# Turning float32 activations and splitting them behind the turn, in the second half of a two-layer block on eight cores

## The chip, the cores and the metric

The kernel runs on the 8 cores of one Trainium2 chip. Every core runs the same program on its own 128 of the 1024 tokens (and on all keys before them), and reads all weights for itself. The metric is the time in microseconds of the slowest core; the lower the better.

## The reference

The reference computes a two-layer transformer on a 1024 x 1024 input in float32. Cut to what matters:

```
h = x
for layer in (0, 1):
    a = rms_norm(h, g[0])
    layer 0: y = concat(top-256 attention, stick-breaking attention) @ w_out_even   # 1024 -> 1024
    layer 1: u, v = split(gelu(a @ w_in_odd))                                       # 1024 -> 2 x 2048
             y = (u * (tril(w_s) @ layer_norm(v) + b)) @ w_out_odd                  # 2048 -> 1024
    h = h + rms_norm(y, g[1])
    gate, up = split(rms_norm(h, g[2]) @ w_ffn_in)                                  # 1024 -> 2 x 2816
    f = (silu(gate) * up) @ w_ffn_out                                               # 2816 -> 1024
    h = h + rms_norm(f, g[3])
```

## The kernel before, in words

**Split operands.** Every large product is made of three bf16 products. A float32 value x is split into high = bf16(x) and low = bf16(x - high); the product sums high*high, high*low and low*high (`mm_tokens`, L330 to L332). So both weights and activations must exist as pairs of bf16 halves.

**Weights.** They come in 102 groups of 128 x 2048 float32 (1 MB each) and one smaller one. SyncE loads a group into a stage buffer (`load`, L266) as soon as the group that used the buffer before is wholly split; there are four such buffers, a fifth from the first FFN on and eight from the second output projection on. ScalarE copies the high half into one of eight slots (`split_hi`, L291), after TensorE is done with the slot's last group (`w_used`); VectorE subtracts to get the low half (`split_lo`, L297); for 12 early groups GpSimd does that. `his(end)` and `los(end)` issue all these up to group `end` at the place of the program where they stand. Each engine works through its own program strictly in its order, so a splitting that stands behind a wait starts after the wait.

**Stages of the second half.** From about 216 us on: output projection of layer 0 (4 groups, `out_rows(0)`); a boundary; the first FFN (`ffn(0)`: 11 blocks of two groups and 24 matmuls each, `in_block`, then 11 groups of `out_rows(1)`); a boundary; the gated layer (16 groups in 8 blocks, the mixing matmuls of L930, then 8 groups of `out_rows(2)`); a boundary; the second FFN, as the first; the last boundary, which stores the output.

**A boundary** (`boundary(b)`, L1113 on ScalarE, L1398 on VectorE) turns the finished rows y in PSUM into the next input. ScalarE sums squares (L1121). VectorE multiplies by the gains (L1412, `ygg`), finds the root, and writes the next input `hg` in four quarters (L1431). Then come the quarters' splitting and turning, then weight splittings (`los`), then the residual (`yg` L1445, `h` L1448), then the next norm's root, further `los`, and after that the FFN's loop begins, whose first product `mult(0)` (L1462) needs the root. On ScalarE the FFN's `silu(0)` (L1148) needs it too.

**Turning before.** Activations have tokens in partitions; as the stationary operand they must be turned. Before the change each quarter goes: ScalarE writes the bf16 high half (L1080), VectorE the low half (L1378), TensorE turns two 128 x 128 pieces of each half (L816, four bf16 transposes), ScalarE copies all four from PSUM into `featT` (L1084). In the first block TensorE turns quarters 0 and 1 ahead of it, quarter 2 after 6 of its matmuls and quarter 3 after 12 (L862 to L864). In the output projection of layer 0 it turns quarter 3 between the second and the third group (L906). In the gated layer the same happens in four parts of 512 columns (L1171, L1517, L916, L1175). In the FFN the product `f` (L1462) is split to `f_part` (L1154 on ScalarE, L1469 on VectorE behind the block's `los`), turned after block n+2 (`turn_ff(n - 2)`, L877), and copied by VectorE (L1476).

**The clock.** TensorE runs `keep_warm` (14 float32 matmuls without use, L902) at each boundary.

Of the kernel before, what the change touches and what calls it, by code (L numbers as in the profile page):

```python
# [142 lines left out]
class Core:  # L143


    def __init__(self, nc, io):
        self.nc, self.io = nc, io

        def at(name, shape, dt, kb):
# [55 lines left out]
        self.hi_tok = at("hi_tok", [P, CW], BF16, 134)  # L205
        self.lo_tok = at("lo_tok", [P, CW], BF16, 122)
# [3 lines left out]
        self.f_part = [at(f"f_part{i}", [P, 2, FB], BF16, kb) for i, kb in enumerate((150, 151, 213))]  # L210
# [31 lines left out]
                 "scaled feat_hi feat_lo feat_turned feat_copied y_first y_squared gains_ready h_done h_squared rstd_ready hg_done "  # L242
                 "gated mult_done f_hi f_lo f_turned fT_copied gelu_done "
                 "rows_landed sw_landed sw_masked v_rstd v_normed sv_ready uv_done uv_hi uv_lo uv_turned uv_copied "
# [130 lines left out]
    def program(self):  # L375
# [20 lines left out]
        with nc.Block() as block:  # L396
# [143 lines left out]
            def _(pe):  # L540
# [265 lines left out]
                def turn_feat(s, i):  # L806

                    c = FEAT_ORDER[s][i]
                    pe.wait_ge(q["feat_lo"], QUARTERS * s + i + 1)
                    if i >= 2:  # L810
                        pe.wait_ge(q["feat_copied"], QUARTERS * s + i - 1)
                    elif s == 0:
                        pe.wait_ge(self.aT_lo[i], 2 * HEADS)
                    for part in range(2):
                        for k in range(2):
                            ins = pe.transpose(self.bank_bf(4 + i % 2)[:, (2 * part + k) * P:(2 * part + k + 1) * P],  # L816
                                               (self.hi_tok, self.lo_tok)[part][:, (2 * c + k) * P:(2 * c + k + 1) * P],
                                               self.ident_bf[:, :])
                    ins.then_inc(q["feat_turned"], 1)
# [30 lines left out]
                def feat_chunk(s, k, order):  # L850

                    if k % 2 == 0:
                        pe.wait_ge(q["feat_copied"], QUARTERS * s + k // 2 + 1)
# [16 lines left out]
                def ffn(layer, g0, s):  # L870
                    def turn_ff(n):
                        m = layer * NFB + n
                        pe.wait_ge(q["f_lo"], m + 1)
                        if n >= 2:
                            pe.wait_ge(q["fT_copied"], m - 1)
                        for i in range(4):
                            ins = pe.transpose(self.bank_bf(4 + n % 2)[:, i * P:(i + 1) * P],  # L877
                                               self.f_part[m % 3][:, i // 2, i % 2 * P:(i % 2 + 1) * P], self.ident_bf[:, :])
                        ins.then_inc(q["f_turned"], 1)

                    for n in range(NFB):
# [5 lines left out]
                        if n >= 2:  # L887
                            turn_ff(n - 2)
                    return lambda i: turn_ff({1: NFB - 2, 3: NFB - 1}[i]) if i in (1, 3) else None

                def ff_chunk(layer):
                    def chunk(k):
                        if k % 2 == 0:
                            pe.wait_ge(q["fT_copied"], layer * NFB + k // 2 + 1)
# [17 lines left out]
                def turn_uv(j):  # L912
                    pe.wait_ge(q["uv_lo"], j + 1)
                    for i, part in enumerate((self.hi_tok, self.lo_tok)):
                        for k in range(4):
                            ins = pe.transpose(self.bank_bf(j)[:, (4 * i + k) * P:(4 * i + k + 1) * P],  # L916
                                               part[:, (4 * j + k) * P:(4 * j + k + 1) * P], self.ident_bf[:, :])
# [18 lines left out]
                def uv_chunk(k):  # L936
                    if k % 4 == 0:
                        pe.wait_ge(q["uv_copied"], k // 4 + 1)
# [7 lines left out]
            def _(act):  # L946
# [131 lines left out]
                def feat_hi(s, c, src):  # L1078

                    act.activation(quarter(self.hi_tok, c), quarter(src, c), ACT.Copy).then_inc(q["feat_hi"], 1)  # L1080

                def feat_copy(s, i):
# [520 lines left out]
```

## Time and profile before

| | us |
|---|---|
| median of three runs | 542.9 |
| lowest and highest run | 541.87, 572.34 |
| the profiled execution's own time | 541.03 |
| its span, on core 6, the slowest | 539.3 |
| spans of the other seven cores | 530.2 to 535.8 |
| TensorE busy, of the span | 475.7 (88%) |
| VectorE busy | 452.5 (84%) |
| ScalarE busy | 334.1 (62%) |
| GpSimd busy | 116.8 (22%) |

All rows below are of core 6 in the profiled execution. Times are microseconds from the start of the core's span, unless ns is written. In a timeline row the first number is the start, the second how long the row's instructions took together, and a bracket at the end the idle time of the engine before them and who ended it. DVE is VectorE, ACT ScalarE, PE TensorE, POOL GpSimd. A matmul's row shows its whole passage (0.38 us for 512 columns), while the next one starts 0.215 us later at the full clock.

### The profile page before, as it was taken

Reading aid. Unit: us, or ns where it says so; the run is one execution under the profiler, and the core shown is the slowest. Engines: PE = TensorE matmul, PEld = TensorE weight load, DVE = VectorE, ACT = ScalarE, POOL = GpSimd, SP = SyncE. Lnnn points to the kernel's source line nnn. Section 1 sums busy time; section 2 is a strip of 40 time slices with the busy share of each in tenths; the row PEclk is TensorE's granted clock in tenths of the full one; section 3 lists DMA queues with packets and bytes.
Section 4 is the critical chain, followed back from the end, with each engine's and each line's share of the span. In section 5 each row is a group of like instructions: output and inputs, shape, how many; then the busy total and the mean of one; then the engine's idle time right before and its main releaser. Section 6 shows DMA issues by size and latency. Waiting matters only on the chain.

```text
span 539.3 us, 7361 instructions; the slowest of 8 cores (530.2 to 539.3 us)
## 1 busy us (share of the span) xinstructions
PE 475.7 (88%) x2853; PEld 247.1 (46%) x2900; DVE 452.5 (84%) x573; ACT 334.1 (62%) x355; POOL 116.8 (22%) x69
## 2 busy tenths in 40 slices
PE   4999999997989699978799998598975988999994
PEld 2534555843445366543344443343442443444441
DVE  2954999969788998877879978889999978999994
ACT  4843551554443679854658756578748566887951
POOL 4810595662232268103000000000004000000000
PEclk9968999999699989989799999899999989899998
DMA  8999264020220225884898999878969998899941
GB/s 219 338 264 280 93 230 157 2 88 1 79 78 1 78 78 179 300 306 156 200 371 302 335 346 346 323 242 283 339 259 329 348 345 278 280 325 332 362 176 39
DMA packets 19794, 122.53 MB, mean 227 GB/s; under 512 B 2480, under 2 KB 3632, under 8 KB 6320
## 3 DMA queue, kind: packets, MB, share of 16 engines
q1 hardware_dynamic: 19456, 121.54, 66.4%
q10 hardware_dynamic: 304, 0.53, 0.4%
q8 instruction: 23, 0.38, 0.3%
q14 instruction: 11, 0.09, 0.1%
HBM read 120.88 MB, written 0.52 MB: 225 GB/s over the span
## 4 chain that ended last, share of the span: by engine, by line
PE 44%; DVE 36%; DMA 7%; ACT 6%; issue 5%; SPq 0%; POOL 0%; ACTq 0%; DVEq 0%; POOLq 0%
DVE w_lo L297 17%; PE ps L332 6%; PE ps L330 6%; PE ps L331 6%; DMA w_stage<-weights 6%; ACT w_hi L291 4%; PE ps L338 3%; PE ps L339 3%; PE ps L337 2%; PE ps L637 2%; PE ps L736 2%; PE ps L709 2%; PE ps L617 2%; PE ps L613 2%; PE ps L615 2%
## 5 line engine op out<-in xcount | busy, mean ns | idle before, releaser
L297 DVE TENSOR_TENSOR w_lo<-w_stage,w_hi 128x2048 bf16<-128x2048 f32 (+1 forms) x91 | 206.8, 2306 | 20.1 <-ACT w_hi L291 20.0
L291 ACT ACTIVATE w_hi<-w_stage 128x2048 bf16<-128x2048 f32 (+1 forms) x101 | 187.7, 1891 | 19.7 <-DMA w_stage<-weights 18.4
L332 PE MATMUL ps<-w_hi,featT 128*128 128x512 bf16 x253 | 98.9, 391 | 0.4
L331 PE MATMUL ps<-w_lo,featT 128*128 128x512 bf16 x248 | 97.4, 393 | 2.1 <-issue 1.3
L330 PE MATMUL ps<-w_hi,featT 128*128 128x512 bf16 x248 | 97.3, 392 | 1.9 <-DVE w_lo L297 1.3
L297 POOL TENSOR_TENSOR w_lo<-w_stage,w_hi 128x2048 bf16<-128x2048 f32 x12 | 49.0, 4086 | 24.6 <-ACT w_hi L291 24.4
L523 POOL TENSOR_TENSOR gains<-gain,gain 128x1024 f32<-128x1024 f32 x3 | 7.1, 2362 | 183.4 <-DVE lo_tok L1517 157.2
L330 PEld LDWEIGHTS ps<-w_hi,featT 128*128 128x128 bf16 x256 | 25.6, 100 | 33.9 <-issue 4.8
L332 PEld LDWEIGHTS ps<-w_hi,featT 128*128 128x128 bf16 x256 | 25.8, 101 | 32.4 <-issue 3.9
L1264 DVE TENSOR_SCALAR_CACHE_REDUCE junk<-score,small 128x1024 bf16<-128x1024 f32 x31 | 39.6, 1278 | 1.0
L331 PEld LDWEIGHTS ps<-w_lo,featT 128*128 128x128 bf16 x256 | 25.7, 100 | 27.5 <-issue 2.4
L339 PE MATMUL ps<-xa,w_lo 128*128 128x128 bf16 (+1 forms) x128 | 35.4, 302 | 0.1
L338 PE MATMUL ps<-xa,w_hi 128*128 128x128 bf16 (+1 forms) x126 | 34.8, 302 | 0.7 <-issue 0.6
L330 PE MATMUL ps<-w_hi,ffT 128*128 128x512 bf16 x86 | 32.7, 380 | 2.2 <-DVE w_lo L297 1.8
L337 PE MATMUL ps<-xa,w_hi 128*128 128x128 bf16 (+1 forms) x124 | 33.6, 297 | 0.0
L332 PE MATMUL ps<-w_hi,ffT 128*128 128x512 bf16 x88 | 33.4, 379 | 0.2
L331 PE MATMUL ps<-w_lo,ffT 128*128 128x512 bf16 x84 | 31.8, 379 | 0.1
L1148 ACT ACTIVATE sg<-ps,small 128x256 f32<-128x256 f32 x22 | 10.4, 472 | 27.3 <-PE ps L332 22.7
L1332 DVE TENSOR_TENSOR aT<-ps,aT 128x512 bf16<-128x512 f32 x32 | 21.2, 685 | 6.9 <-ACT aT L1038 6.7
L1038 ACT ACTIVATE aT<-ps 128x512 bf16<-128x512 f32 x32 | 18.5, 593 | 13.7 <-PE ps L736 13.5
L736 PE MATMUL ps<-ident,cum 128*128 128x128 f32 x96 | 16.6, 304 | 8.3 <-POOL cum L487 4.3
L551 PE MATMUL ps<-xT,w_idx 128*128 128x512 f32 x32 | 17.5, 674 | 7.2 <-DMA xT<-xT 7.0
(206 smaller groups left out, 894.6 us busy)
## 6 DMA issues: line engine op xcount, KB each, us to landing
w_stage<-weights SPq DMA_DIRECT2D x102, 1024.0 KB, 9.3
xT<-xT SPq DMA_DIRECT2D x8, 512.0 KB, 10.5
gain<-gains SPq DMA_DIRECT2D x7, 512.0 KB, 10.5
w_idx<-w_idx SPq DMA_DIRECT2D x8, 194.0 KB, 9.7
sw<-spatial_w SPq DMA_DIRECT2D x1, 1024.0 KB, 9.2
v_gain<-v_rows SPq DMA_DIRECT2D x1, 1024.0 KB, 10.8
v_bias<-v_rows SPq DMA_DIRECT2D x1, 1024.0 KB, 12.4
vis<-hidden SPq DMA_DIRECT2D x1, 512.0 KB, 20.0
```

The source lines that it names most:

```text
L291: eng.activation(hi, src, ACT.Copy).then_inc(self.hi_done, 1)
L297: eng.tensor_tensor(self.w_lo[SLOT_OF[g]][:, a:b], self.stage[STAGE_OF[g]][:, a:b], self.w_hi[SLOT_OF[g]][:, a:b], ALU.subtract).then_inc( ...
L330: pe.matmul(out, x_hi, hi, start=first, stop=False)
L331: pe.matmul(out, x_hi, lo, start=False, stop=False)
L332: return pe.matmul(out, x_lo, hi, start=False, stop=last)
L337: pe.matmul(out, hi, x_hi, start=first, stop=False)
L338: pe.matmul(out, hi, x_lo, start=False, stop=False)
L339: return pe.matmul(out, lo, x_hi, start=False, stop=last)
L736: ins = pe.transpose(self.ps[:, bank, j * P:(j + 1) * P], src[:, (4 * c + j) * P:(4 * c + j + 1) * P], self.ident[:, :])
L1038: act.activation(self.aT[n % 2][:, 0, c * HALF:(c + 1) * HALF], self.ps[:, turn_bank(n, c), :], ACT.Copy).then_inc(self.aT_hi[c], 1)
L1264: link(dve, dve.tensor_scalar(self.junk16[:, :], self.score[:, :], self.thr_f, None, ALU.is_ge, ALU.add, accum_out=self.count))
L1332: dve.tensor_tensor(self.aT[n % 2][:, 1, half], self.ps[:, turn_bank(n, c), :], self.aT[n % 2][:, 0, half], ALU.subtract).then_inc(self.aT ...
```

## The change

It reverses the order of turning and splitting. TensorE turns the float32 values themselves (two float32 transposes for a quarter or an FFN block, four for a part of the gated layer, in place of four and eight bf16 ones). ScalarE then copies the turned values from PSUM as bf16: the high half. VectorE subtracts that from the values in PSUM: the low half. The buffers `hi_tok`, `lo_tok` and `f_part` and the copies behind the turn go away.

Four places of the order change with it. Each engine's `feat_hi` and `feat_lo` of a quarter now stand behind the turn of that quarter (on VectorE: `feat_lo(b + 1, c)` ahead of `next_in(2 + c)`). For the attention's output all four `feat_lo` stand ahead of `los`, and all four `feat_hi` ahead of `his`. In the FFN `turn_ff(n - 1)` stands behind block n, where `turn_ff(n - 2)` stood. In the gated layer two weight splittings and `uv(2)` stand ahead of `uv_lo(0)`.

```
 def turn_feat(s, i):                                   # TensorE
-    pe.wait_ge(q["feat_lo"], QUARTERS * s + i + 1)
+    if s:
+        pe.wait_ge(q["hg_done"], QUARTERS * (s - 1) + i + 1)
+    elif i < 2:
+        pe.wait_ge(q["ob_copied"], 1)
+        pe.wait_ge(self.aT_lo[i], 2 * HEADS)
+    else:
+        pe.wait_ge(q["scaled"], 4 * i - 4)
     if i >= 2:
-        pe.wait_ge(q["feat_copied"], QUARTERS * s + i - 1)
...
+        pe.wait_ge(q["feat_lo"], QUARTERS * s + i - 1)
+    for k in range(2):
+        ins = pe.transpose(self.ps[:, 4 + i % 2, k * P:(k + 1) * P],
+                           (self.hg if s else self.o_cat)[:, (2 * c + k) * P:(2 * c + k + 1) * P],
+                           self.ident[:, :])
...
 def turn_ff(n):                                        # TensorE
-    pe.wait_ge(q["f_lo"], m + 1)
+    pe.wait_ge(q["mult_done"], m + 1)
     if n >= 2:
-        pe.wait_ge(q["fT_copied"], m - 1)
+        pe.wait_ge(q["f_lo"], m - 1)
...
     in_block(g0, n, s, n % 4)
-    if n >= 2:
-        turn_ff(n - 2)
+    if n:
+        turn_ff(n - 1)
...
-                for j in (2, 3):                       # ScalarE, gated layer
-                    uv_hi(j)
+                uv_hi(0)
+                uv_hi(1)
                 for j in (2, 3):
                     self.his(act, G_GO + LEAD - 3 + j)
-                    uv_copy(j)
+                    uv_hi(j)
...
-                act.wait_ge(q["scaled"], HEADS)        # ScalarE, output projection of layer 0
-                feat_hi(0, 1, self.o_cat)
-                feat_copy(0, 2)
+                feat_hi(0, 2)
+                feat_hi(0, 3)
                 self.his(act, G_WO + 1 + AHEAD)
-                feat_copy(0, 3)
...
+                def feat_lo(s, i):                     # VectorE
                     dve.wait_ge(q["feat_hi"], QUARTERS * s + i + 1)
+                    part = self.featT[:, FEAT_ORDER[s][i], :, :]
+                    dve.tensor_tensor(part[:, 2:4, :].rearrange("p k n -> p (k n)"), self.ps[:, 4 + i % 2, 0:2 * P],
+                                      part[:, 0:2, :].rearrange("p k n -> p (k n)"), ALU.subtract).then_inc(q["feat_lo"], 1)
...
                     for c in range(QUARTERS):          # VectorE, boundary
+                        feat_lo(b + 1, c)
                         if c < 2:
                             next_in(2 + c)
-                        feat_lo(b + 1, c, self.hg)
                     self.los(dve, min(split + 3, after))
...
+                        if n:                          # VectorE, ffn
+                            f_lo(layer, n - 1)
                         self.los(dve, g0 + 2 * n + 2 + lead(layer, n))
...
-                feat_lo(0, 3, self.o_cat)              # VectorE, output projection of layer 0
+                for i in range(QUARTERS):
+                    feat_lo(0, i)
                 self.los(dve, G_WO + 2 + AHEAD)
...
                 uv(1)                                  # VectorE, gated layer
+                self.los(dve, G_GU + 6 + LEAD)
+                uv(2)
                 uv_lo(0)
                 uv_lo(1)
-                self.los(dve, G_GU + 6 + LEAD)
-                uv(2)
                 uv(3)
                 uv_lo(2)
                 uv_lo(3)
```

## Rows read from the trace of the kernel before

**Rows 1.** Busy time by stage, in order PE, PEld, DVE, ACT, POOL; clock, DMA share, GB/s.
```profile
312.00:340.00 28.00, 25.85 (x132) 12.80 (x132) 21.57 (x13) 18.28 (x14) 0.00 (x0) 1.00 1.00 348
...
460.00:532.00 72.00, 71.50 (x351) 33.11 (x355) 67.18 (x57) 51.98 (x44) 0.00 (x0) 0.99 0.77 269
```

**Rows 2.** Groups by line: name, shapes, count | busy us, mean ns.
```profile
L1332 DVE TENSOR_TENSOR aT<-ps,aT 128x512 bf16<-128x512 f32 x32 | 21.2, 685 | 6.9 <-ACT aT L1038 6.7
...
L1469 DVE TENSOR_TENSOR f_part<-f,f_part 128x256 bf16<-128x256 f32 x22 | 9.2, 420 | 0.5 <-ACT f_part L1154 0.5
...
L1476 DVE COPY ffT<-ps 128x512 bf16<-128x512 bf16 x22 | 9.2, 416 | 0.5 <-PE ps L877 0.5
...
L1517 DVE TENSOR_TENSOR lo_tok<-u,hi_tok 128x512 bf16<-128x512 f32 x4 | 2.7, 686 | 0.2
...
L1080 ACT ACTIVATE hi_tok<-o_cat 128x256 bf16<-128x256 f32 x4 | 1.6, 414 | 0.0
```

**Rows 3.** TensorE's timeline: float32 transposes in the attention, bf16 ones in the FFN.
```profile
148.35 0.60 PE L736 MATMUL ps<-ident,cum 128*128 128x128 f32 x4
...
148.78 0.38 PE L337 MATMUL ps<-xa,w_hi 128*128 128x512 bf16 x1
...
288.61 0.39 PE L877 MATMUL ps<-ident_bf,f_part 128*128 128x128 bf16 x4
...
288.83 0.38 PE L330 MATMUL ps<-w_hi,featT 128*128 128x512 bf16 x1
...
294.01 0.39 PE L877 MATMUL ps<-ident_bf,f_part 128*128 128x128 bf16 x4
```

**Rows 4.** Timelines of ScalarE, TensorE and VectorE in the output projection of layer 0.
```profile
219.67 5.52 ACT L291 ACTIVATE w_hi<-w_stage 128x2048 bf16<-128x2048 f32 x3
...
223.40 0.28 PE L816 MATMUL ps<-ident_bf,hi_tok 128*128 128x128 bf16 x2
...
221.63 8.90 DVE L297 TENSOR_TENSOR w_lo<-w_stage,w_hi 128x2048 bf16<-128x2048 f32 x4 [0.41 <-ACT w_hi L291]
230.44 0.68 DVE L1412 TENSOR_TENSOR ygg<-ps,gains 128x512 f32<-128x512 f32 x1
```

**Rows 5.** VectorE's timeline from the first boundary into the first FFN.
```profile
233.08 0.88 DVE L1431 SCALAR_TENSOR_TENSOR hg<-ygg,small,h_gain 128x256 f32<-128x256 f32 x2
...
244.37 1.41 DVE L1445 SCALAR_TENSOR_TENSOR yg<-ps,small,gain 128x512 f32<-128x512 f32 x2
...
253.30 0.48 DVE L1462 SCALAR_TENSOR_TENSOR f<-ps,small,sg 128x256 f32<-128x256 f32 x1 [0.61 <-ACT sg L1148]
```

**Rows 6.** TensorE's timeline in the first boundary's first block.
```profile
237.03 0.63 PE L331 MATMUL ps<-w_lo,featT 128*128 128x512 bf16 x1
...
237.46 0.63 PE L332 MATMUL ps<-w_hi,featT 128*128 128x512 bf16 x1
```

**Rows 7.** Busy time of the four microseconds ahead of the first FFN's loads.
```profile
252.00:256.00 4.00, 2.50 (x12) 0.95 (x10) 2.04 (x6) 3.27 (x3) 0.00 (x0) 1.00 0.00 0
```

**Rows 8.** VectorE's timeline at the second boundary.
```profile
343.16 0.88 DVE L1431 SCALAR_TENSOR_TENSOR hg<-ygg,small,h_gain 128x256 f32<-128x256 f32 x2
...
357.34 1.40 DVE L1445 SCALAR_TENSOR_TENSOR yg<-ps,small,gain 128x512 f32<-128x512 f32 x2
```

**Rows 9.** VectorE's timeline behind the gated layer's mixing.
```profile
405.28 2.15 DVE L1510 SCALAR_TENSOR_TENSOR u<-ps,small,u 128x128 f32<-128x128 f32 x8
...
409.93 21.14 DVE L297 TENSOR_TENSOR w_lo<-w_stage,w_hi 128x2048 bf16<-128x2048 f32 x8 [1.11 <-ACT w_hi L291]
431.00 0.68 DVE L1412 TENSOR_TENSOR ygg<-ps,gains 128x512 f32<-128x512 f32 x1
```

**Rows 10.** Timelines at the second FFN's start, VectorE's row first, then TensorE's.
```profile
455.69 0.48 DVE L1462 SCALAR_TENSOR_TENSOR f<-ps,small,sg 128x256 f32<-128x256 f32 x1
...
457.13 0.40 PE L877 MATMUL ps<-ident_bf,f_part 128*128 128x128 bf16 x4 [2.11 <-DVE f_part L1469]
...
464.23 0.39 PE L877 MATMUL ps<-ident_bf,f_part 128*128 128x128 bf16 x4
```

More of the change, by code:

```diff
@@ L241, in __init__ @@
                  "z_ready raised_soft soft_done soft_masked sub_done a_done a_masked pv_done logits_ready masked raised inverted ob_copied "
-                 "scaled feat_hi feat_lo feat_turned feat_copied y_first y_squared gains_ready h_done h_squared rstd_ready hg_done "
-                 "gated mult_done f_hi f_lo f_turned fT_copied gelu_done "
-                 "rows_landed sw_landed sw_masked v_rstd v_normed sv_ready uv_done uv_hi uv_lo uv_turned uv_copied "
+                 "scaled feat_turned feat_hi feat_lo y_first y_squared gains_ready h_done h_squared rstd_ready hg_done "
+                 "gated mult_done f_turned f_hi f_lo gelu_done "
+                 "rows_landed sw_landed sw_masked v_rstd v_normed sv_ready uv_done uv_turned uv_hi uv_lo "
                  "gain2_landed out_landed").split()
@@ L912, in turn_uv @@
                 def turn_uv(j):
[L913 to L917, printed above, removed]
+                    pe.wait_ge(q["uv_done"], j + 1)
+                    for k in range(4):
+                        ins = pe.transpose(self.ps[:, j, k * P:(k + 1) * P], self.u[:, (4 * j + k) * P:(4 * j + k + 1) * P],
+                                           self.ident[:, :])
                     ins.then_inc(q["uv_turned"], 1)
@@ L937, in uv_chunk @@
                     if k % 4 == 0:
-                        pe.wait_ge(q["uv_copied"], k // 4 + 1)
+                        pe.wait_ge(q["uv_lo"], k // 4 + 1)
                     return self.uvT[:, k // 4, k % 4, :], self.uvT[:, k // 4, 4 + k % 4, :]
@@ L1125, in boundary @@
                     if b < 3:
-                        for c in range(QUARTERS):
-                            act.wait_ge(q["hg_done"], QUARTERS * b + c + 1)
-                            feat_hi(b + 1, c, self.hg)
-                            if c in (1, 2):
-                                feat_copy(b + 1, c - 1)
+                        feat_hi(b + 1, 0)
+                        feat_hi(b + 1, 1)
                         self.his(act, min(split + 1, after))
                         for c in (2, 3):
-                            feat_copy(b + 1, c)
+                            feat_hi(b + 1, c)
                             self.his(act, min(split + c, after))
@@ L1515, in uv_lo @@
                     dve.wait_ge(q["uv_hi"], j + 1)
-                    part = slice(j * BANK, (j + 1) * BANK)
-                    dve.tensor_tensor(self.lo_tok[:, part], self.u[:, part], self.hi_tok[:, part], ALU.subtract
-                                      ).then_inc(q["uv_lo"], 1)
+                    part = self.uvT[:, j, :, :]
+                    dve.tensor_tensor(part[:, 4:8, :].rearrange("p k n -> p (k n)"), self.ps[:, j, :],
+                                      part[:, 0:4, :].rearrange("p k n -> p (k n)"), ALU.subtract).then_inc(q["uv_lo"], 1)
                 self.los(dve, G_GU + 4 + LEAD)
```

93 lines of the change are left out of this document (28 added, 65 removed).

## The prediction

> **What bounds the kernel now.** I read busy time by stage first, then the groups by line, then each engine's timeline around every place where the change moves something, because shares of the whole span mix stages with different limits. The change lies behind 216 us, and three bounds follow one another there. From 312 to 340 us, the end of the first FFN, the DMA engines are busy all the time at 348 GB/s while TensorE and VectorE have idle time; from 460 us to the end of the second FFN it is TensorE, 71.5 of 72 us [rows 1]. Between these, at each stage's start, the order of VectorE's own queue decides: it goes from one weight splitting to the next without a pause for 21 us and straight into the next boundary's first multiplication [rows 9], and it does the same at the first boundary [rows 4]. Where the loads are the bound, what counts is when they start again: ahead of the first FFN they rest entirely for 4 us [rows 7], because the eight slots and the stage buffers are full, and the next splittings stand behind `mult(0)` on VectorE and `silu(0)` on ScalarE.
>
> **What is removed, and what it is worth.** In each of the 22 FFN blocks VectorE loses a copy of 416 ns, and its subtraction of 420 ns stays, now with a PSUM source [rows 2]: 22 x 0.416 = 9.2 us less work. It is worth next to nothing in the steady part. A block lasts 294.01 - 288.61 = 5.40 us on TensorE [rows 3], with no pause in it, and that doesn't shrink: four bf16 transposes take a slot of 288.83 - 288.61 = 0.22 us; four float32 ones take 148.78 - 148.35 = 0.43 us, so two take 0.22 us [rows 3]. I take 0; the bounds are -0.1 us and +0.1 us a block. VectorE's share of the gain is free time where TensorE or the DMA engines are last. As to the PSUM source, the subtraction of 512 columns takes 685 ns from PSUM and 686 ns from SBUF [rows 2], so I take 420 ns for 256 columns from either; the bounds are 400 and 480 ns.
>
> The Trainium skill's "VectorE: DVE Perf Modes", in the section on the TRN2 errata, gives VectorE a fixed part of 120 cycles for PSUM sources against 58 for SBUF ones; at its 0.96 GHz that would be an estimated 65 ns more for each of the 42 subtractions of the change (22, 16 and 4), 2.7 us of VectorE's time in all. By that rule the sum would be up to 1 us longer, as most of these subtractions are covered; here the rows of 685 and 686 ns disagree with it, and I go by them.
>
> In the attention's tail, two ScalarE copies of 0.41 us (`feat_hi` of quarters 2 and 3) vanish from between the heads' work [rows 2]. They lie between copies on which the chain runs: I take -0.7 us, between -0.8 and 0.
>
> **What is moved, and what waits behind it.** All four waits below are of one kind: a half can be made only after TensorE has turned the quarter, TensorE turns quarters 2 and 3 (or parts) between its matmuls, and weight splittings stand behind that wait on the same queue.
>
> *Output projection of layer 0.* Quarter 3 is turned at 223.40 us, between TensorE's groups [rows 4]. Before, its copy stood behind three weight splittings on ScalarE, which began at 219.67 us; now `feat_hi(0, 3)` stands ahead of all four. It can end at 223.4 + 0.45 for the turn + 0.4 = 224.25 us, so the splittings begin 4.6 us later; VectorE's four move from 221.63 to about 226.1 us, and with them `ygg` at 230.44, which stands right behind them [rows 4]. Nothing else holds `ygg`: ScalarE's four splittings of 1.84 us end at 231.6 and the squares by 233 us, before VectorE's end at 234.9. Term: **+4.5 us**. The least is 0 if the splittings didn't hold `ygg`, but its row starts where theirs ends; the most is the shift of ScalarE, 4.6.
>
> *First boundary.* From `hg` at 233.08 to `yg` at 244.37 VectorE needs 11.3 us [rows 5]. Now, counted from `hg`: turn and high half of quarter 0 by 1.45, low half by 1.9, so TensorE's first matmul starts at 2.0 (before it was about 3.5, as 237.03 is the second). Six of them at the half clock, 237.46 - 237.03 = 0.43 us each [rows 6], end at 4.6; quarter 2 is turned there, six more end at 7.45, and quarter 3's low half is ready at 8.85, for which VectorE waits though two weight splittings are next. These take 4.2 us more: `yg` at 13.1. Term: **+1.8 us**, between +0.5 (the clock at its full level, 12 matmuls in 2.6 us) and +2. `mult(0)` at 253.30 [rows 5] follows `yg`, ScalarE's next two splittings and VectorE's follow `silu(0)` and `mult(0)`, and SyncE's loads follow these [rows 7]. From then to 340 us the transfers are the bound [rows 1], so both terms reach the second boundary whole.
>
> *Second boundary.* The same order, with three splittings: `hg` 343.16 to `yg` 357.34 is 14.2 us [rows 8]. Quarter 3's low half ends at about 8.6, three splittings at 2.2 make 15.2. Term: **+1.1 us**, between 0 and +2; VectorE has hardly a pause in the gated layer behind it.
>
> *Gated layer.* After `uv(3)` VectorE has both low halves at once, and eight splittings start at 409.93 [rows 9]. Before, the first two `uv_lo` (2 x 0.69 us [rows 2]) and two splittings came ahead of `uv(2)` at 405.28 [rows 9]. Now those two `uv_lo` come last: the splittings end at 405.28 - 1.4 = 403.9, `uv(2)`, half of the row's 2.15, at 405.0, `uv_lo(0)` at 405.7, where TensorE begins its output product (12 matmuls of 0.215 us a group, 2.6 us). Group 0 ends at 408.3, part 2 is turned in 0.43 [rows 3], group 1 ends at 411.4, part 3 is turned by 411.8; ScalarE's half takes 0.6, VectorE's 0.7: the eight splittings begin at 413.2. `ygg` at 431.00 stands right behind them [rows 9]. Term: **+3.3 us**, between +1 (if the transfers of the three new stage buffers had been late anyway) and +3.5. GpSimd's `gains(2)`, which waits for `uv_lo` as well, moves along.
>
> *Second FFN's start.* Before, TensorE did three blocks, then waited 2.11 us for the first turn at 457.13, and came to the second at 464.23, behind block 3 [rows 10]. Now the first turn stands behind block 1. Block 2 ended at 457.13 - 2.11 = 455.0 [rows 10], so block 1 at 449.6, and with the first matmul 1.5 us earlier TensorE gets there at about 448. It waits for `mult(0)`, which ends at 455.69 + 0.48 = 456.2 us [rows 10], or 456.9 with 0.7 for the third boundary's order. Then come the turn (0.2), block 2 (5.2, and 1.6 for the half clock after a pause, as block 3 has it now: 464.23 - 457.13 = 7.1 against 5.4), a turn and block 3: 469.3 us. Term: **+5.1 us**, between +3.3 (no slow clock) and +6.5. Nothing behind it can give that back, as TensorE is the bound to the end [rows 1]. The first FFN has the same move; there `mult(0)` ends at 253.8 [rows 5], and the first turn now stands behind two more splittings of 2.2 us, 0.42 for `f_part` and a block, so the two moves nearly cancel, and the transfers cover what is left.
>
> **The sum.** -0.7 + 4.5 + 1.8 + 1.1 + 3.3 + 5.1 = +15.1 us, against the profiled execution's own 541.0 (span 539.3 and 1.7 around it): 556.1. The median of the runs shown, 542.9, is 1.9 us above that execution, so the forecast is **558 us**.
>
> **Rivals.**
> - *The waits at the splittings are covered.* VectorE's late start in the output projection and behind the gated layer would be absorbed by slots that are full and loads already queued. For it: the loads rest 4 us at 252 us [rows 7]. Against it: that rest is ended by `mult(0)`, which moves too. Then only 1.8, 1.1 and 5.1, less 0.7, remain: 550 us.
> - *Not slower.* The earlier first matmul of each boundary, 3 x 1.5 us, and VectorE's free 9.2 us, of which a block can use little beside TensorE's 5.40 us (an estimate of 0.1 x 22 = 2.2 us), decide: 542.9 - 4.5 - 2.2 - 0.7 = 536 us. It decides if `mult(0)` comes no later than TensorE's end of block 1. The profile speaks against it: 456.2 against 448.
> - *Float32 turning is dearer than in the attention,* say twice the row, because every matmul around it has fast bf16 weights: 0.22 us x 11 blocks of the second FFN and 0.4 us in each of three boundaries, 3.6 us: 562 us. The contiguous slot of 0.43 us for four, between such matmuls, speaks against it [rows 3].
>
> **Chances and range.** Forecast 0.55, the covered waits 0.25, not slower 0.1, dearer turning 0.1. A measurement of this kernel tells a change of about 2% from none, 532 to 553.8 us. Faster by over 2%: 0.03, from the tail of the second rival. Slower by over 2%: nearly all of the forecast and the third, a bit of the first, 0.62. Within: 0.35. The range is 546 to 564 us: it takes in the first and third rivals and leaves out the second and the tails.
>
> **What would show it.** In the profile after: the four splittings of the output projection begin near 226 us on core 6's scale and `ygg` right behind them; VectorE idles before quarter 3's low half at each boundary; a pause of 8 us or more on TensorE behind block 1 of the second FFN, ended by `mult(0)`; eight splittings behind `uv_lo(3)` with some 3 us of waits ahead; blocks of 5.40 us as before. The prediction is wrong if these waits are there and the transfers' end doesn't move with them, or if TensorE's blocks become shorter.

## The result and the profile after

| | before | changed |
|---|---|---|
| median, runs beside each other | 547.55 us (4 runs, 541.87 to 572.34) | 572.92 us (4 runs, 557.49 to 586.78) |
| ratio | 1 | 1.0299, 95% interval 1.0202 to 1.0395 |

The change makes the kernel 3.0% slower, about 16 us. The medians differ by more than that because in some executions the cores of a die show a lower granted TensorE clock for part of the time; the ratio leaves these executions out, and the table below leaves such cores out of the stages in which they show it.

I cut the second half of each core at seven instructions that both kernels have: the last pair of the attention's low halves (`aT`), the first `hg` of each of the three boundaries that have one, `mult(0)` of each FFN, and the last `h`. A stage runs from the start of one to the start of the next, the last stage to the end of `h`, and each entry is a median over cores. The changed kernel has two profiled executions (it was run again as the first experiment), so up to 16 cores; the others have one, with 8.

| stage, us | before | changed | difference | predicted |
|---|---|---|---|---|
| A: `aT` to first `hg` (output projection) | 17.4 | 21.9 | +4.5 | +4.5 |
| B: first `hg` to `mult(0)` | 20.4 | 21.6 | +1.2 | +1.8 |
| C: `mult(0)` to second `hg` (first FFN) | 90.5 | 90.0 | -0.6 | 0 |
| D: second `hg` to third `hg` (gated layer) | 89.1 | 97.3 | +8.2 | +1.1 + 3.3 |
| E: third `hg` to `mult(0)` of layer 1 | 21.4 | 21.8 | +0.4 | +0.7 (part of 5.1) |
| F: `mult(0)` to last `h` (second FFN) | 81.1 | 84.9 | +3.8 | +4.4 (part of 5.1) |

The differences are taken before rounding. They add up to 17.5 us, the predicted ones, without the attention's tail, to 15.8. In the tail, the last sixteen `aT` subtractions take 17.78 us from the first's start to the last's on the changed kernel's cores and 18.32 us before: 0.5 us less.

The rows of this section are of core 0 of the profiled execution, which spans 545.9 us at a mean granted clock of 0.950.

**Stage A.** ScalarE's and VectorE's timelines in the output projection of layer 0 (first number start, second duration, in brackets the idle time ahead and what ended it):

```profile
217.21 0.38 ACT L1080 ACTIVATE featT<-ps 128x256 bf16<-128x256 f32 x1 [5.01 <-PE ps L816]
217.50 7.30 ACT L288 ACTIVATE w_hi<-w_stage 128x2048 bf16<-128x2048 f32 x4
...
217.63 0.42 DVE L1356 TENSOR_TENSOR featT<-ps,featT 128x256 bf16<-128x256 f32 x1 [4.97 <-ACT featT L1080]
219.43 8.90 DVE L294 TENSOR_TENSOR w_lo<-w_stage,w_hi 128x2048 bf16<-128x2048 f32 x4 [1.37 <-ACT w_hi L288]
228.24 0.68 DVE L1385 TENSOR_TENSOR ygg<-ps,gains 128x512 f32<-128x512 f32 x1
```

ScalarE idles 5.01 us for the turn of quarter 3, VectorE 4.97 us behind it, and all four weight splittings of each come after that. `ygg` follows VectorE's run without a gap, as in [rows 4], 4.5 us later.

**Stage B.** VectorE, then TensorE, at the first boundary; `hg` starts at 230.88:

```profile
236.35 0.42 DVE L1356 TENSOR_TENSOR featT<-ps,featT 128x256 bf16<-128x256 f32 x1 [2.10 <-ACT featT L1080]
238.42 0.42 DVE L1356 TENSOR_TENSOR featT<-ps,featT 128x256 bf16<-128x256 f32 x1 [1.65 <-ACT featT L1080]
238.76 4.48 DVE L294 TENSOR_TENSOR w_lo<-w_stage,w_hi 128x2048 bf16<-128x2048 f32 x2
243.16 1.40 DVE L1418 SCALAR_TENSOR_TENSOR yg<-ps,small,gain 128x512 f32<-128x512 f32 x2
...
233.58 0.63 PE L328 MATMUL ps<-w_lo,featT 128*128 128x512 bf16 x1
234.01 0.63 PE L329 MATMUL ps<-w_hi,featT 128*128 128x512 bf16 x1
...
235.51 0.38 PE L816 MATMUL ps<-ident,hg 128*128 128x128 f32 x2
```

VectorE idles 2.10 and 1.65 us for quarters 2 and 3, although ScalarE has made the first splitting's high half by 234.82 and the second's by 238.11. TensorE comes to the turns (from 231.51) after a pause of 6.03 us, which `hg` on VectorE ends. On this core only the first matmuls have the half clock's spacing (0.43 us from 233.58 to 234.01); the turn of quarter 2 at 235.51 has the full clock's passage again. `yg` comes 12.28 us behind `hg`, against 11.3 in [rows 5]; over the sixteen cores it is 12.1 to 13.1, median 12.7, against a median of 11.5 before.

**Stage D.** VectorE behind the gated layer, GpSimd there, and TensorE in the output product:

```profile
401.24 1.28 DVE L1490 TENSOR_TENSOR uvT<-ps,uvT 128x512 bf16<-128x512 f32 x2
...
407.61 0.69 DVE L1490 TENSOR_TENSOR uvT<-ps,uvT 128x512 bf16<-128x512 f32 x1 [4.05 <-ACT uvT L1159]
410.64 0.69 DVE L1490 TENSOR_TENSOR uvT<-ps,uvT 128x512 bf16<-128x512 f32 x1 [2.33 <-ACT uvT L1159]
...
411.50 4.24 POOL L520 TENSOR_TENSOR gains<-gain,gain 128x1024 f32<-128x1024 f32 x1 [160.95 <-DVE uvT L1490]
...
402.07 0.38 PE L327 MATMUL ps<-w_hi,uvT 128*128 128x512 bf16 x1 [4.14 <-DVE uvT L1490]
...
402.88 0.63 PE L327 MATMUL ps<-w_hi,uvT 128*128 128x512 bf16 x1
403.31 0.63 PE L328 MATMUL ps<-w_lo,uvT 128*128 128x512 bf16 x1
...
406.35 0.60 PE L915 MATMUL ps<-ident,u 128*128 128x128 f32 x4
```

VectorE idles 4.05 and 2.33 us between the four low halves, and the eight splittings start at 411.25, 10.0 us after the first low half. TensorE waits 4.14 us, and after two matmuls at the full spacing the next eight come at about the half clock's (0.38 to 0.43 us).

**Stage F.** TensorE around the first turn of the second FFN, and VectorE's `mult(0)`:

```profile
458.14 0.69 PE L877 MATMUL ps<-ident,f 128*128 128x128 f32 x2 [8.03 <-DVE f L1437]
458.62 0.63 PE L327 MATMUL ps<-w_hi,featT 128*128 128x512 bf16 x1
459.05 0.63 PE L328 MATMUL ps<-w_lo,featT 128*128 128x512 bf16 x1
...
466.45 0.38 PE L877 MATMUL ps<-ident,f 128*128 128x128 f32 x2
...
457.60 0.87 DVE L1437 SCALAR_TENSOR_TENSOR f<-ps,small,sg 128x256 f32<-128x256 f32 x2
```

A pause of 8.03 us behind block 1, ended by `mult(0)`, and then a block whose first matmuls are 0.43 us apart. The turn after it is 8.31 us later; the next seven are 5.39 to 5.40 us apart.

**The new operations' prices**, groups by line over core 0 (count, busy us and mean ns, idle ahead):

```profile
L1448 DVE TENSOR_TENSOR ffT<-ps,ffT 128x256 bf16<-128x256 f32 x22 | 9.1, 416 | 0.8 <-ACT ffT L1144 0.8
L1356 DVE TENSOR_TENSOR featT<-ps,featT 128x256 bf16<-128x256 f32 x16 | 6.8, 424 | 16.8 <-ACT featT L1080 16.7
L1490 DVE TENSOR_TENSOR uvT<-ps,uvT 128x512 bf16<-128x512 f32 x4 | 2.7, 688 | 6.4 <-ACT uvT L1159 6.4
```

The subtraction from PSUM takes 416 to 424 ns for 256 columns and 688 for 512, where from SBUF it took 420 and 686 [rows 2]. What grew is not in the busy column but in the last: 16.8 us of idle time ahead of `featT`, 6.4 ahead of `uvT`.

### The profile page after: what moved, and what is told of

Same layout as the page of the kernel before. It is cut to its first block, busy times and chain, and to the rows that moved or that the text cites. A ratio compares the mean times of both kernels' runs of the same rounds, so it can differ in the third digit from the quotient of the medians.

```text
span 571.4 us, 7185 instructions; the slowest of 8 cores (545.9 to 571.4 us)
## 1 busy us (share of the span) xinstructions
PE 496.3 (87%) x2808; PEld 251.0 (44%) x2808; DVE 445.7 (78%) x551; ACT 320.8 (56%) x335; POOL 116.8 (20%) x69
## 4 chain that ended last, share of the span: by engine, by line
PE 52%; DVE 30%; DMA 9%; ACT 4%; issue 4%; POOL 0%; ACTq 0%; SPq 0%; DVEq 0%; POOLq 0%
DVE w_lo L294 15%; PE ps L327 9%; PE ps L328 9%; PE ps L329 9%; DMA w_stage<-weights 6%; PE ps L548 3%; DVE cum L1302 2%; PE ps L706 2%; DMA kaki<-kika 2%; PE ps L334 2%; PE ps L335 2%; ACT w_hi L288 2%; PE ps L733 2%; PE ps L336 2%; PE ps L610 2%
## 5 line engine op out<-in xcount | busy, mean ns | idle before, releaser
L288 ACT ACTIVATE w_hi<-w_stage 128x2048 bf16<-128x2048 f32 (+1 forms) x101 | 187.5, 1894 | 18.5 <-DMA w_stage<-weights 17.4
L327 PE MATMUL ps<-w_hi,featT 128*128 128x512 bf16 x256 | 104.3, 407 | 7.8 <-DVE w_lo L294 4.4
L328 PE MATMUL ps<-w_lo,featT 128*128 128x512 bf16 x256 | 103.8, 405 | 0.0
L329 PE MATMUL ps<-w_hi,featT 128*128 128x512 bf16 x256 | 103.5, 404 | 0.0
L520 POOL TENSOR_TENSOR gains<-gain,gain 128x1024 f32<-128x1024 f32 x3 | 9.0, 2986 | 195.4 <-DVE uvT L1490 165.5
L327 PEld LDWEIGHTS ps<-w_hi,featT 128*128 128x128 bf16 x256 | 26.4, 103 | 41.9 <-issue 13.4
L329 PEld LDWEIGHTS ps<-w_hi,featT 128*128 128x128 bf16 x256 | 26.5, 103 | 34.7 <-issue 13.5
L327 PE MATMUL ps<-w_hi,ffT 128*128 128x512 bf16 x88 | 36.0, 409 | 2.1 <-DVE w_lo L294 2.0
L328 PE MATMUL ps<-w_lo,ffT 128*128 128x512 bf16 x88 | 35.9, 408 | 0.0
L329 PE MATMUL ps<-w_hi,ffT 128*128 128x512 bf16 x88 | 35.9, 408 | 0.0
L335 PE MATMUL ps<-xa,w_hi 128*128 128x128 bf16 (+1 forms) x128 | 35.5, 303 | 0.0
L334 PE MATMUL ps<-xa,w_hi 128*128 128x128 bf16 (+1 forms) x128 | 35.5, 303 | 0.0
L1037 ACT ACTIVATE aT<-ps 128x512 bf16<-128x512 f32 x32 | 18.5, 593 | 14.2 <-PE ps L733 14.0
L548 PE MATMUL ps<-xT,w_idx 128*128 128x512 f32 x32 | 17.5, 674 | 7.2 <-DMA xT<-xT 7.2
```

Of the source, the lines that this page charges most:

```text
L288: eng.activation(hi, src, ACT.Copy).then_inc(self.hi_done, 1)
L327: pe.matmul(out, x_hi, hi, start=first, stop=False)
L328: pe.matmul(out, x_hi, lo, start=False, stop=False)
L329: return pe.matmul(out, x_lo, hi, start=False, stop=last)
L334: pe.matmul(out, hi, x_hi, start=first, stop=False)
L335: pe.matmul(out, hi, x_lo, start=False, stop=False)
```

## The experiments

The theory: the operations are no dearer; the time goes to halves that stand ahead of weight splittings on the same queue, and to the first turn behind block 1. The rivals: the gains or losses are covered by the loads; float32 turning or PSUM sources cost the time.

**The changed kernel again.**

> The changed kernel once more, for a profile and a time beside the kernel before. Theory (four late starts, each a weight splitting or a block that stands behind a wait for a turn): ratio to before 1.02 to 1.04, some +15 us; in the profile, from the third boundary's hg to the last h the time grows by 5 to 6 us, from the second boundary's hg to the third's by 4 to 6 us. Rival (disturbed clocks make the difference): ratio about 1.00 to 1.01 with undisturbed dies.

568.29 us median (563.49 to 600.7, 6 runs), the kernel before beside it 544.51; there is no ratio for it. Its cores stand in the table above and repeat the medians of stages A to F within 1.1 us.

**The first turn behind block 2**, and with it `f_hi` on ScalarE and `f_lo` on VectorE in the same way:

```
-                        if n:
-                            turn_ff(n - 1)
+                        if n == 2:
+                            turn_ff(0)
+                        if n >= 2:
+                            turn_ff(n - 1)
```

> The changed kernel, but the first FFN turn of each layer stands behind block 2, together with the second, on all three engines. Theory: gives back about 5 us (TensorE does block 2 while mult(0) is not there), all of it between the third boundary and the end; mult to mult unchanged at 5.40 us. Rival (TensorE's pause is given back later anyway, as VectorE or the loads are last): 0 to 1 us.

Ratio 1.0104 (0.9969 to 1.0238). Stage F is 78.0 us on all cores: 6.9 less than in the changed kernel and 3.1 less than before. Stage C is 90.9. TensorE on core 3:

```profile
464.08 0.83 PE L877 MATMUL ps<-ident,f 128*128 128x128 f32 x4 [1.43 <-DVE f L1441]
464.75 0.38 PE L327 MATMUL ps<-w_hi,featT 128*128 128x512 bf16 x1
464.96 0.38 PE L328 MATMUL ps<-w_lo,featT 128*128 128x512 bf16 x1
```

The pause is 1.43 us in place of 8.03, and the next matmuls are 0.21 us apart: the clock was never lost. Before, it waited 2.11 us on core 6 and did lose it [rows 10]. So the whole of stage F's loss is the place of one turn, with the half clock as part of it, and the new turning saves 3 us here: the first turn needs no halves (before it came 1.45 us behind `mult(0)`'s start on core 3, here 0.54), the clock stays, and the steady blocks take 5.40 us where they took up to 5.47.

**Two splittings ahead of quarter 3, output projection.** `feat_hi(0, 3)` and `feat_lo(0, 3)` back behind the first splittings:

```
-                feat_hi(0, 3)
                 self.his(act, G_WO + 1 + AHEAD)
+                feat_hi(0, 3)
...
-                for i in range(QUARTERS):
+                for i in range(3):
                     feat_lo(0, i)
+                self.los(dve, G_WO + AHEAD)
+                feat_lo(0, 3)
```

> The changed kernel, but quarter 3's high half stands behind three weight splittings on ScalarE and its low half behind two on VectorE, as before the change. Theory of the prediction: the four splittings of VectorE begin 4 to 4.5 us earlier against the attention's end, ygg too, and all of it comes through to the end: -4.5 us. Rival: the loads that follow are the bound up to the second boundary and have slack at their start, so the first boundary comes 4.5 us earlier and the second one hardly at all: 0 to -1 us in the end.

Ratio 1.0133 (1.0032 to 1.0234). Stage A is 16.8 us, 5.1 less than in the changed kernel. Stage C stays at 89.7: the loads take nothing back. Stage B is 19.9, 1.7 less, which I had not expected. VectorE, then TensorE at the first boundary, on core 0:

```profile
215.72 4.68 DVE L294 TENSOR_TENSOR w_lo<-w_stage,w_hi 128x2048 bf16<-128x2048 f32 x2 [1.38 <-ACT w_hi L288]
220.33 0.41 DVE L1356 TENSOR_TENSOR featT<-ps,featT 128x256 bf16<-128x256 f32 x1
220.66 4.48 DVE L294 TENSOR_TENSOR w_lo<-w_stage,w_hi 128x2048 bf16<-128x2048 f32 x2
...
228.32 0.74 PE L816 MATMUL ps<-ident,hg 128*128 128x128 f32 x4 [1.15 <-DVE hg L1404]
...
229.96 0.38 PE L328 MATMUL ps<-w_lo,featT 128*128 128x512 bf16 x1
230.18 0.38 PE L329 MATMUL ps<-w_hi,featT 128*128 128x512 bf16 x1
```

The trace shows where stage B's 1.7 us come from. `hg` no longer comes late behind `keep_warm`, so TensorE's pause ahead of the first turn is 0.96 to 1.56 us in place of 6.03. In the ten microseconds from `hg` the granted clock is 1.00 on six of the eight cores, where stage B takes 19.9 us; on the other two it is 0.83, and they take 21.0. In the changed kernel it is 0.64 to 0.79 there on all sixteen cores. The late splittings of stage A thus cost a second time in stage B.

**Splittings between the gated layer's halves.** `los(G_GO + 3)` ahead of `uv_lo(2)` and `los(G_GO + 4)` ahead of `uv_lo(3)`.

> The changed kernel, but one weight splitting stands ahead of each of uv_lo(2) and uv_lo(3) on VectorE. Theory: VectorE's two waits of 2.1 and 2.3 us vanish, the third boundary's ygg comes 3 to 3.3 us earlier against the mixing, and the end too: -3 us. Rival (the transfers are late there): -0 to -1 us, and the splittings wait for ScalarE's halves, these for loads.

There is no ratio for this one. All eight cores had a granted clock of 0.80 to 0.82 in stages B and C and 0.85 in stage D, so only cores with the same clocks can be set beside them. Stage D is 91.2 us on seven of the eight, against 95.0 on five of the six cores of the changed kernel with 0.80 to 0.82 and 0.84: 3.8 us less. VectorE's idle time around the last two halves is 2.7 us on core 0, where it was 6.4 on core 0 above:

```profile
414.56 2.28 DVE L294 TENSOR_TENSOR w_lo<-w_stage,w_hi 128x2048 bf16<-128x2048 f32 x1
417.66 0.69 DVE L1490 TENSOR_TENSOR uvT<-ps,uvT 128x512 bf16<-128x512 f32 x1 [0.82 <-ACT uvT L1159]
419.46 2.29 DVE L294 TENSOR_TENSOR w_lo<-w_stage,w_hi 128x2048 bf16<-128x2048 f32 x1 [1.11 <-ACT w_hi L288]
...
423.13 17.07 DVE L294 TENSOR_TENSOR w_lo<-w_stage,w_hi 128x2048 bf16<-128x2048 f32 x6 [0.78 <-ACT w_hi L288]
```

**Splittings between the boundary's quarters.**

```
+                        if c >= 2:
+                            self.los(dve, min(split + c - 1, after))
                         feat_lo(b + 1, c)
```

> The changed kernel with one edit: at each boundary VectorE makes a weight splitting that is ready ahead of the low half of quarter 2 and one ahead of that of quarter 3, instead of all of them behind quarter 3. In the changed kernel VectorE waits 2.1 to 2.4 us for quarter 2 and 1.65 us for quarter 3, and two splittings are 4.4 us. Theory (the wait at the splittings is what the boundaries lost): hg to yg shrinks by about 2 us at the first two boundaries, so that the time is some 3 to 4 us below the changed kernel's, a ratio to the kernel before of about 1.02. Rival A (the low halves come so late then that TensorE waits for them instead): quarter 2's low half ends about 1 us later, TensorE's first block is longer by that, and mult(0) comes no earlier; ratio unchanged at 1.03. Rival B (the loads take the gain back): hg to mult(0) is shorter, and mult(0) to the next boundary longer by the same.

554.71 us median (549.58 to 565.23, 4 runs); there is no ratio for this one either. Stages B, D and E are 19.2, 93.5 and 19.3 us: 2.4, 3.8 and 2.5 less than in the changed kernel, together twice what I expected. C is 89.5, so rival B is out. Rival A is seen in part and does not decide: on core 0 TensorE waits 1.74 us at quarter 3 where it waited 0.20, but `yg` comes at 10.26 us behind `hg` instead of 12.28.

```profile
232.29 2.29 DVE L294 TENSOR_TENSOR w_lo<-w_stage,w_hi 128x2048 bf16<-128x2048 f32 x1 [0.61 <-ACT w_hi L288]
234.50 0.42 DVE L1356 TENSOR_TENSOR featT<-ps,featT 128x256 bf16<-128x256 f32 x1
236.04 2.29 DVE L294 TENSOR_TENSOR w_lo<-w_stage,w_hi 128x2048 bf16<-128x2048 f32 x1 [1.12 <-ACT w_hi L288]
```

**All four orders.**

> The changed kernel (turning float32, halves split behind the turn) with four queue orders mended together: the first turn of each FFN behind block 2, two splittings ahead of quarter 3's halves in the output projection, and one or two ahead of the last two halves at the boundaries and in the gated layer. Theory (the change lost its time by orders alone, and splitting behind the turn is itself no dearer): -5 us in the output projection, -1 to -2 at each of two boundaries, -4 to -5 in the gated layer, -6.4 us in the second FFN, together -17 to -19 us against the changed kernel; with a ratio of 1.03 for that one, 0.995 to 1.0. Rival (parts of the loss lie in the operations themselves, or the gains overlap at the loads): ratio 1.01 or more.

Ratio 0.9903 (0.9865 to 0.9942), 537.11 us median of 10: 1% faster than the kernel before. The stages are 16.8, 17.6, 89.7, 90.8, 19.3 and 78.2 us, together 25.0 less than in the changed kernel and 7.5 less than before. The gains do not overlap. Only stage D is still above the kernel before, by 1.7 us, and the trace shows why. `yg` comes 1.3 us earlier behind the second `hg` than before (medians). But TensorE still waits 4.14 us for the first low half and does its first group at the half clock, so VectorE idles 1.7 to 2.8 us ahead of the third half; and the splittings meet both of GpSimd's products (last section), 0.9 us more than before. From the first `uv` to `ygg` it is 36.1 to 37.2 us against 33.6.

**One part of the change in the kernel before: the output projection's order.** ScalarE's copy of turned quarter 3 ahead of its splittings, and `dve.wait_ge(q["feat_copied"], 4)` ahead of VectorE's.

> The kernel before with one part of the change alone, the order in layer 0's output projection: ScalarE copies turned quarter 3 ahead of its weight splittings, and VectorE waits for that copy ahead of its own. Theory (the order is what costs): last attention subtraction to first hg grows from 17.4 by 4.5 us, the rest stays but for about 1 us that the loads give back before the second boundary; ratio 1.005 to 1.01. Rival 'covered': hg moves, and the stage from the first mult(0) to the second hg shrinks by the same 4.5 us; ratio 1.00.

Ratio 1.007 (1.0026 to 1.0114). Stage A is 22.1 us, 4.7 more than before; stages B, C and D stay within 0.2 us. Stage E is 22.2, 0.8 more: its granted clock is 0.92 on seven of eight cores, where in the kernel before it is on four. The rival "covered" is out for this stage.

**Another part in the kernel before: the first turn behind block 1.**

```
+                        if n == 1:
+                            turn_ff(0)
-                        if n >= 2:
+                        if n >= 3:
                             turn_ff(n - 2)
```

> The kernel before with one part of the change alone: in both FFNs TensorE's first turn of block 0's activations stands behind block 1 instead of block 2; bf16 turning and splitting ahead of it stay. Theory: TensorE waits behind block 1 until mult(0) and both halves are done, about 1.4 us behind mult(0)'s start, then does block 2 partly at the half clock (about 7 us), so that mult(0) to the end of the second FFN grows from 81.1 by 5 to 6 us, 4 of them in the place where the changed kernel lost 4.2; in the first FFN little or nothing reaches the second boundary, since the loads bound it. Ratio 1.01. Rival (the loss in the changed kernel belongs to float32 turning or the splitting from PSUM): at most 1 us, ratio 1.00.

Ratio 1.0219 (1.0157 to 1.0282). Stage F is 85.9 us, 4.8 more, where I had expected 5 to 6. Stage C is 95.1, 4.6 more, which I had put at little or nothing. TensorE's first turn and VectorE in the first FFN, core 3:

```profile
254.69 0.61 PE L877 MATMUL ps<-ident_bf,f_part 128*128 128x128 bf16 x4 [10.59 <-DVE f_part L1471]
...
248.07 0.48 DVE L1464 SCALAR_TENSOR_TENSOR f<-ps,small,sg 128x256 f32<-128x256 f32 x1 [0.61 <-ACT sg L1150]
249.80 4.49 DVE L297 TENSOR_TENSOR w_lo<-w_stage,w_hi 128x2048 bf16<-128x2048 f32 x2 [1.24 <-ACT w_hi L291]
254.21 0.42 DVE L1471 TENSOR_TENSOR f_part<-f,f_part 128x256 bf16<-128x256 f32 x1
```

With bf16 turning the first turn hangs on a low half that stands behind two splittings: TensorE idles 10.59 us and goes on 6.6 us behind `mult(0)`'s start. In the changed kernel it hangs on `mult(0)` alone, idles 7.07 us and goes on 0.54 us behind it, and stage C loses nothing. That the loads cover the one pause and not the other is how I read this; no run varies the pause alone.

**The turning made twice** in every FFN block:

```
-                        for i in range(2):
+                        for i in (0, 1, 0, 1):
```

> The changed kernel with the float32 turning of every FFN block made twice into the same place, so each block has two transposes more. Theory (a float32 transpose takes a slot of 0.11 us, as four take 0.43 us in the rows): blocks of the second FFN last 5.61 to 5.62 us in place of 5.40, and mult(0) to the end grows from 84.3 to 85.8 by 2.4 to 2.6 us. Rival (float32 turning among the fast bf16 weight loads costs twice that or more): blocks of 5.8 us or more.

One execution, 563.05 us. Turns of the second FFN, core 5:

```profile
469.04 0.60 PE L877 MATMUL ps<-ident,f 128*128 128x128 f32 x4
474.66 0.60 PE L877 MATMUL ps<-ident,f 128*128 128x128 f32 x4
```

5.61 to 5.62 us a block in place of 5.40: 0.11 us a float32 transpose, among bf16 matmuls as in the attention [rows 3]. Stage F grows by 2.0 us (86.9), less than the 2.4 to 2.6 that I expected. The rival "dearer turning" is out.

**The boundary's order in the kernel before.**

> The kernel before with the boundary order alone: VectorE makes a splitting that is ready ahead of the low half of quarter 2 and one ahead of that of quarter 3. It separates what the change brings from what this order brings. Theory: VectorE's waits there are only 0.97 and 0.37 us in the kernel before, and the low halves come ahead of the turning, so that TensorE waits for them; hg to mult(0) stays at 20 to 22 us within 1 us, ratio 0.995 to 1.01. Rival (the order is worth as much there as in the changed kernel, 2.4 us a boundary, and what was faster in the kernel with all four orders is this alone): hg to mult(0) 18 us, ratio 0.985 to 0.99.

Ratio 1.0204 (1.0116 to 1.0291): 2% slower. Both the theory and the rival missed. Stages B, D and E grow by 3.1, 3.9 and 4.0 us; stage C is 0.9 shorter. VectorE, ScalarE and TensorE of core 3 at the first boundary:

```profile
233.75 2.29 DVE L297 TENSOR_TENSOR w_lo<-w_stage,w_hi 128x2048 bf16<-128x2048 f32 x1 [3.43 <-ACT w_hi L291]
235.96 0.42 DVE L1378 TENSOR_TENSOR lo_tok<-hg,hi_tok 128x256 bf16<-128x256 f32 x1
239.30 2.29 DVE L297 TENSOR_TENSOR w_lo<-w_stage,w_hi 128x2048 bf16<-128x2048 f32 x1 [2.92 <-ACT w_hi L291]
...
237.37 1.90 ACT L291 ACTIVATE w_hi<-w_stage 128x2048 bf16<-128x2048 f32 x1
...
236.44 0.28 PE L816 MATMUL ps<-ident_bf,hi_tok 128*128 128x128 bf16 x2 [2.89 <-DVE lo_tok L1378]
```

With bf16 turning the low half comes ahead of the turn. Put behind a splitting, it makes TensorE wait (2.89 us), ScalarE's copy behind the turn is late, the next weight's high half behind that copy is late, and VectorE waits 2.92 us for it. With the low half behind the turn that ring is not there. So this order is no gain of its own: it pays only together with the change.

**All orders, but the first FFN's turn left behind block 1.**

> The kernel with all four orders, but for the first FFN, whose first turn stands behind block 1 as in the change. Theory (with float32 turning the early turn costs nothing in the first FFN, since the loads bound it; 88.2 to 90.7 us from mult(0) to the second boundary in the changed kernel against 90.1 to 93.2 with the late turn): the same time as with all four orders, ratio 0.99, or up to 1 us less. Rival (in the first FFN TensorE's wait reaches the end too, as it did with the early turn in the kernel before, 5 us): ratio 0.995 to 1.0.

Ratio 0.9854 (0.9764 to 0.9945), 535.44 us median of 6. Stage C is 90.3 us against 89.7. The intervals of this kernel and of the one with all orders overlap, so which is faster stays open. The rival, 0.995 to 1.0, is out, by little in the ratio and clearly in the stage: it wanted 5 us more in stage C, and there are 0.6.

## Why the prediction came out, point by point

Forecast 558 us, range 546 to 564. The ratio of 1.0299 on the 541 us of the kernel before is 557. The waits that the forecast named are there, at the places that it named, and undoing each gives its loss back. What it had wrong is mostly TensorE's clock behind such a wait: held too long at the first boundary, left out in the gated layer. The sizes of several terms were off by up to 3.8 us and partly cancelled, so that the sum came within a microsecond is in part luck.

- **Attention's tail, -0.7:** measured -0.5.
- **Output projection, +4.5:** measured +4.5; the four splittings begin at 226.1 us on the scale of [rows 4], as forecast. Undone it gives 5.1, done alone in the kernel before it costs 4.7. That it costs once more, through the clock in stage B, was not in the working.
- **First boundary, +1.8:** measured +1.2. The step that failed is the half clock: I let it hold for twelve matmuls, and on core 0 it held for five of the first six. Where it held for eleven (core 1 of the second execution), `yg` came 13.14 us behind `hg`, the forecast's 13.1. The working also took 4.2 us for two splittings, which are 4.4 by [rows 4].
- **"Both terms reach the second boundary whole":** nearly. Stage C is shorter by 0.6 us, on single cores by up to 2.3. The kernel before with the output projection's order shows nothing given back.
- **Second boundary and gated layer, +1.1 and +3.3:** measured +8.2; these are the terms that were mis-sized most. At the boundary `yg` comes 1.3 us later in the medians, about as forecast (though the working's own 15.2 less 14.2 is 1.0). The step that failed lies in the gated layer: the working let TensorE do all twelve matmuls of its first output group at the full clock, and left out that a wait of 4.14 us costs it. Take core 3 of before and core 4 of the changed kernel's second execution, 7.0 us apart in this stage. `yg` is 1.14 us of it. The eight splittings come 4.98 us later still, where I had 3.3: the working put them 8.2 us behind the start of the first low half, and they came at 10.0, as eight of the twelve matmuls were 0.43 us apart in place of 0.215, 1.7 us. The remaining 0.9 us is the length of the eight splittings, 22.01 against 21.14 us, which now meet both of GpSimd's products; I had these only "move along". On seven of the ten cores in the table's entry all twelve matmuls came at the half clock's spacing, VectorE idled 5.1 to 5.3 us ahead of the third half in place of 4.05, and the stage took 97.2 to 97.9 us. That is the median.
- **Second FFN's start, +5.1:** stages E and F, +4.2. From `mult(0)`'s start to the turn behind block 3 I had 12.9 us; it took 12.75 on core 4 of the second execution (before 8.55 on core 3, so +4.2). What came out smaller is the rest. The +0.7 ahead of `mult(0)`, for which the prediction gives no working, is +0.4, and that is a median over two kinds of core: before, stage E took 22.1 us on four cores with a granted clock of 0.83 in the ten microseconds from `hg`, the predicted core 6 among them, and 20.8 on four with 1.00; in the changed kernel it took 21.8 on all, with 1.00. And the steady blocks gave back a little.
- **Blocks of 5.40 us as before, 0 ± 0.1:** 5.40 us after; before they were 5.41 to 5.47 us in the second FFN on core 3. The row of 5.40 had been read in the first FFN. So the blocks did become shorter, which stands among the signs of being wrong, but by 0.06 us at most, inside the bounds.
- **First FFN's early turn, nothing:** measured nothing, but my reason (two moves cancel, loads cover the rest) was only half of it: in the kernel before the same early turn cost 4.6 us in this stage. In the changed kernel the turn has lost the low half ahead of it.
- **PSUM source:** by the rows -4 to +4 ns. The page "VectorE: DVE Perf Modes" of the Trainium skill (TRN2 errata) would have had an estimated 65 ns more for each; the rows of the changed kernel disagree with it, as those of before did.

Of the rivals, "covered waits" is refuted for the output projection by two runs from both sides, and for the gated layer by the like-clocked cores; "dearer turning" by the doubled one. "Not slower" named the right condition, that `mult(0)` comes no later than the end of the last block ahead of the turn; with the turn behind block 2 that is nearly so, and stage F is then 3.1 us below the kernel before.

Left open: why one and the same pause costs the clock on some cores and not on others (last section).

## What to carry to other kernels

When a step is moved behind another engine's work, look at what stands behind it on its own in-order queue: here 25 us of the stages hung on the order of a dozen instructions, and none of them on the instructions' price. Put work that is ready between a request to another engine and the use of its answer. Test a new order again with each change of the dependences: the same order was worth 8.7 us with the low half behind the turn and cost 11 us with it ahead.

## What the runs showed of the hardware

- **A wait costs TensorE twice.** The pause of 8.03 us was followed by a block at half clock for its first matmuls (0.43 us apart), a pause of 1.43 us was not (0.21 us apart); the one of 4.14 us was followed by eight to twelve matmuls at the half clock's spacing, on some cores after up to four at the full one. The length of the pause alone does not decide: ahead of the third boundary's first turn TensorE paused 1.94 us on all eight cores of the kernel before, and in the ten microseconds from `hg` the granted clock was 0.83 on four of them and 1.00 on the other four.
- **GpSimd and VectorE hold each other up.** While GpSimd multiplies the gains, two of the eight weight subtractions behind the gated layer take 4.44 us instead of 2.28 in the changed kernel; before, one takes 4.44 and the first 3.56. In the changed one GpSimd's first product takes 4.24 us, where it took 2.36 as it began in a wait of VectorE (core 6 of the kernel before, at 408.99). The eight subtractions on core 4 of the changed kernel's second execution, duration in ns as lowest, median and highest:

```profile
L294 DVE TENSOR_TENSOR w_lo<-w_stage,w_hi x8: 2276/2278/4442, 410.9 to 430.6; 128x2048 bf16<-128x2048 f32 x8
```

  The Trainium skill's page "SBUF — State Buffer" ("Who interferes with whom") states that a VectorE instruction with two SBUF inputs contends with a GpSimd one that reads SBUF, and that the contention is an exclusive lock. The trace agrees: the second and the third subtraction are each longer by 2.16 us, nearly one subtraction's 2.28.
- **A level between the two clocks.** On cores 4 to 7 of the changed kernel's profiled execution the second FFN took 100 us at a granted clock of 0.81. On cores 2 and 3 the first FFN ran at 0.81, the matmuls 0.26 us apart, neither 0.215 nor 0.43, while cores 0 and 1 of the same die had the full clock. Busy times, granted clock, DMA share and GB/s of one such stretch, core 2:

```profile
280.00:320.00 40.00, 39.73 (x158) 17.83 (x160) 31.44 (x24) 28.40 (x27) 0.00 (x0) 0.81 0.95 313
```

  The Trainium skill's page "TensorE: Matmul & The Clock Gate" (Part 1) tells of a limiter that takes a whole die to 13/16 of full speed, 1.95 GHz, for which 512 columns are an estimated 0.26 us. The level agrees; that it is the whole die agrees for cores 4 to 7 and not for cores 2 and 3.
